# Decay differences by DMA-broadcast running sums, and the next tile's key product and turning moved ahead, in a hybrid decoder layer

**Profile.** How to read it: one execution, slowest core, us unless ns; L and a number is a source line. 1 busy time by engine, 2 the same in 40 slices (tenths; PEclk the granted TensorE clock), 3 DMA queues, 4 the chain that set the end, 5 groups by cost and what they waited for, 6 DMA issues and landing times. The chain is left out here.

```text
span 1696.8 us, 30477 instructions; the slowest of 8 cores (1666.2 to 1696.8 us)
## 1 busy us (share of the span) xinstructions
PE 1322.0 (78%) x10618; PEld 819.0 (48%) x10618; DVE 917.0 (54%) x1526; ACT 790.9 (47%) x1484; POOL 753.6 (44%) x725
## 2 busy tenths in 40 slices
PE   3877888898827888889888988873993198888882
PEld 1344434454425555555555555541672165565651
DVE  1854776777736666666565666652572034344442
ACT  1433444454426666665656666651330144444431
POOL 4734645555513333333343333431774116565645
PEclk8988999999959999999999999996995599899986
DMA  9904122311124334333333221115223976878750
GB/s 144 167 21 102 48 53 63 72 44 32 34 65 101 76 101 89 89 87 94 77 101 94 51 63 39 39 38 141 87 75 117 324 267 231 303 273 289 283 198 25
DMA packets 65073, 195.02 MB, mean 115 GB/s; under 512 B 7712, under 2 KB 33440, under 8 KB 58528
## 3 DMA queue, kind: packets, MB, share of 16 engines
q0 software_dynamic: 19680, 129.30, 28.9%
q1 hardware_dynamic: 45248, 63.78, 11.9%
HBM read 206.86 MB, written 69.36 MB: 163 GB/s over the span
## 5 line engine op out<-in xcount | busy, mean ns | idle before, releaser
L391 DVE SCALAR_TENSOR_TENSOR acc<-raw,cw,acc 128x512 f32<-128x512 f32 (+1 forms) x288 | 256.9, 895 | 141.3 <-ACT acc L343 106.1
L915 ACT ACTIVATE PT<-bank 128x512 bf16<-128x512 f32 x288 | 172.2, 598 | 112.9 <-PE bank L811 99.0
L1055 POOL TENSOR_TENSOR A<-A,beta 128x512 bf16<-128x512 f32 x32 | 33.2, 1036 | 375.4 <-DVE A L958 375.4
L267 PE MATMUL bank<-xT,wsl 128*128 128x512 bf16 (+1 forms) x768 | 173.2, 375 | 30.2 <-DMA wsl<-w_sl 20.4
L1272 PE MATMUL bank<-exT,W 128*128 128x256 bf16 x1408 | 172.9, 280 | 0.0
L1272 PEld LDWEIGHTS bank<-exT,W 128*128 128x128 bf16 x1408 | 140.3, 101 | 33.2 <-issue 6.8
L1484 DVE TENSOR_TENSOR t<-bank,sg 128x512 f32<-128x512 f32 x44 | 29.9, 681 | 217.3 <-PE bank L1272 217.3
L969 DVE CAST Bk<-bank 128x512 bf16<-128x512 f32 x128 | 88.2, 689 | 86.4 <-PE bank L718 86.3
L1284 PE MATMUL bank<-W,he 128*128 128x512 bf16 x352 | 96.3, 423 | 41.3 <-DVE he L1488 41.3
L267 PEld LDWEIGHTS bank<-xT,wsl 128*128 128x128 bf16 x768 | 77.3, 104 | 105.7 <-issue 55.9
L806 PE MATMUL bank<-qT,kT 128*128 128x256 bf16 x576 | 112.7, 277 | 12.7 <-ACT PT L915 12.6
(11 more groups left out here) (263 smaller groups left out, 2857.0 us busy)
## 6 DMA issues: line engine op xcount, KB each, us to landing
s_we<-w_e POOLq DMA_DIRECT2D x16, 1536.0 KB, 11.0
s_hx<-c_pad SPq DMA_DIRECT2D x11, 1032.0 KB, 7.0
hin<-s_hx SPq DMA_DIRECT2D x11, 1032.0 KB, 16.1
xT<-xT POOLq DMA_DIRECT2D x8, 1024.0 KB, 10.7
xt<-x_own SPq DMA_DIRECT2D x16, 512.0 KB, 4.0
wsl<-w_sl POOLq DMA_DIRECT2D x20, 256.0 KB, 40.6
s_kn<-qc SPq DMA_DIRECT2D x32, 128.0 KB, 1.8
s_vc<-vc SPq DMA_DIRECT2D x32, 128.0 KB, 1.8
```

What stands on the lines that cost most here:

```text
L267: ins = pe.matmul(bk[:, 0:n], lhsT=wsl[slice_of(u)][:, c, :], rhs=x[:, c, t0:t0 + n], start=(c == 0), stop=(c == 7))
L391: ins = dve.scalar_tensor_tensor(out=acc[m][:, 0:w], in0=raw[m][:, k:k + w], scalar=cw[:, comp_of(u), k:k + 1], in1=acc[m][:, 0:w], op0=AL ...
L915: act.activation(out=PT[u % 3][:], in_=S[:], func=AF.Exp, scale=SCALE)._wait_ge(t_sc, u + 1).then_inc(t_ex, 1)
```

**Timings so far.**

| what | value |
|---|---|
| time, median of 3 runs | 1696.64 us (1690.6 to 1696.73) |
| the profiled execution's own time | 1698.39 us |
| its span, slowest core | 1696.8 us |
| spans of the 8 cores | 1666.2 to 1696.8 us |
| PE busy | 1322.0 us, 78% |
| DVE busy | 917.0 us, 54% |
| ACT busy | 790.9 us, 47% |
| POOL busy | 753.6 us, 44% |

**Computes.**

```python
g = jnp.cumsum(g, axis=-1)                       # in each chunk of 64
decay = jnp.exp(jnp.where(incl, g[..., :, None] - g[..., None, :], -jnp.inf))
a_mat = jnp.where(strict, jnp.einsum('bhncd,bhnsd->bhncs', k_beta, k) * decay, 0.0)
lhs = a_mat + jnp.eye(DN_CHUNK, dtype=f32)
w_c = lax.linalg.triangular_solve(lhs, k_beta * jnp.exp(g)[..., None], ...)
u_c = lax.linalg.triangular_solve(lhs, v_beta, ...)
qk = jnp.einsum('bhncd,bhnsd->bhncs', q, k) * decay
q_dec = q * jnp.exp(g)[..., None]
k_dec = k * jnp.exp(g[..., -1:] - g)[..., None]

def step(state, inp):
    qk_c, qd_c, wc, uc, kd_c, gl_c = inp
    v_new = uc - jnp.einsum('bhck,bhkv->bhcv', wc, state)
    o_c = jnp.einsum('bhck,bhkv->bhcv', qd_c, state) + jnp.einsum('bhcs,bhsv->bhcv', qk_c, v_new)
    state = state * gl_c[..., None, None] + jnp.einsum('bhck,bhcv->bhkv', kd_c, v_new)
    return state, o_c
```

**Modification.** The mask product of the prologue also gives the running sums: one copy stays as columns (`Gc`), and one turned copy (`Gt`) is written to DRAM and read back for each tile, broadcast over the 128 partitions (`GR`), by a DMA. GpSimd makes `Gc - GR` and adds the causal mask, now f32; ScalarE takes exponentials of it (`Dm`), and in owned tiles also of `GR` itself (`EG`), with which GpSimd makes `QD`. The product with `ones` and `DG` is gone. Beta goes into `Db` on GpSimd ahead of the key product, so that VectorE makes `A0` in one operation. The turning of the next tile's keys and values, with VectorE's three scalings, goes into round 7, the key product with `A0` into round 8, and the other steps of `prep` move up by one round. Declarations of semaphores and the renaming of buffers are left out here.

```diff
+    C.s_gr = nc.dram_tensor('s_gr', [NTL * NH, 128], F32, kind="Internal").ap()
...
-    m['c_nmask'] = f(np.where(M2, 0.0, -BIG))
+    m['c_nmask'] = f(np.where(M2, 0.0, -1e30))
...
-    nmask = sb('nmask', [128, 128], BF16)
+    nmask = sb('nmask', [128, 128], F32)
...
-    GM = f2('GM', [128, NH, 128], F32)
+    GR = f2('GR', [128, 512], F32)
...
+    Gc, Gt = sp1, sp2
...
         @block.tensor
...
+            def turn(t):
+                b, ts_ = t // 2, slice((t % 2) * 128, (t % 2 + 1) * 128)
+                pe.wait_ge(ld[b % 3], 32 * (b // 3 + 1))
+                if t:
+                    pe.wait_ge(d_y, 5 * t)
+                for h in range(NH):
+                    pe.transpose(H2_bf[:, hs(h)], kn[b % 3][:, h, ts_], C.ident_bf[:])
+                    ins = pe.transpose(H2_bf[:, 512 + h * 128:640 + h * 128], vc[b % 3][:, h, ts_], C.ident_bf[:])
+                ins.then_inc(p_tr, 1)
...
+            def keys(t):
+                K, ts_ = kn[(t // 2) % 3], slice((t % 2) * 128, (t % 2 + 1) * 128)
+                if t:
+                    pe.wait_ge(d_bb, 4 * t)
+                for h in range(NH):
+                    ins = pe.matmul(H1[:, hs(h)], lhsT=K[:, h, ts_], rhs=K[:, h, ts_], start=True, stop=True)
+                ins.then_inc(p_kk, 1)
...
             def prep(t, r):
...
-                K, VC, Q = kn[b % 3], vc[b % 3], qn[(b // 2) % 2]
+                K, Q = kn[b % 3], qn[(b // 2) % 2]
...
                 if r == 0:
-                    pe.wait_ge(g_gm, t + 1)
...
-                    pe.matmul(H0[:], lhsT=M1, rhs=GM[t % 2][:].rearrange("p h k -> p (h k)"), start=True, stop=False)
-                    pe.matmul(H0[:].rearrange("p (h k) -> p h k", h=NH), lhsT=C.ident_bf[:], rhs=nmask[:].unsqueeze(1).to_broadcast([128, NH, 128]),
-                              start=False, stop=True).then_inc(p_d, 1)
-                    pe.wait_ge(ld[b % 3], 32 * (b // 3 + 1))
-                    if t and owned(t - 1):
-                        pe.wait_ge(d_qd, local(t - 1) + 1)
-                    for h in range(NH):
-                        ins = pe.matmul(H1[:, hs(h)], lhsT=K[:, h, ts_], rhs=K[:, h, ts_], start=True, stop=True)
-                    ins.then_inc(p_kk, 1)
-                    if t:
-                        pe.wait_ge(d_y, 5 * t)
-                    for h in range(NH):
-                        pe.transpose(H2_bf[:, hs(h)], K[:, h, ts_], C.ident_bf[:])
-                        ins = pe.transpose(H2_bf[:, 512 + h * 128:640 + h * 128], VC[:, h, ts_], C.ident_bf[:])
-                    ins.then_inc(p_tr, 1)
-                elif r == 1:
-                    pe.wait_ge(g_a, t + 1)
+                    pe.wait_ge(d_a0, t + 1)
...
-                elif r <= 6:
-                    k = r - 2
+                elif r <= 5:
+                    k = r - 1
                     if k == 0:
...
-                    if k == 4 and owned(t):
-                        pe.wait_ge(g_dg, o + 1)
-                        pe.matmul(H1[:], lhsT=ones[:], rhs=DG[:], start=True, stop=True).then_inc(p_eg, 1)
-                elif r == 7:
+                elif r == 6:
...
-                else:
+                elif r == 7:
...
+                    if t + 1 < NTL:
+                        turn(t + 1)
+                elif t + 1 < NTL:
+                    keys(t + 1)
...
             def scan(t, r):
...
-                            pe.wait_ge(d_qd, local(t) + 1)
+                            pe.wait_ge(g_qd, local(t) + 1)
...
+            pe.matmul(SV[:, 0:128], lhsT=gg[:].rearrange("p t h -> p (t h)"), rhs=M1, start=True, stop=True).then_inc(c_gtr, 1)
...
-            pe.wait_ge(c_one, 1)
-            pe.wait_ge(k_nmask, 16)
+            pe.wait_ge(c_gr, 1)
...
+            turn(0)
+            keys(0)
             for i, (t, r) in enumerate(rounds):
...
         @block.scalar
...
+            def decay(t):
+                if t:
+                    act.wait_ge(g_db, t)
+                    if owned(t - 1):
+                        act.wait_ge(g_dq, local(t - 1) + 1)
+                act.activation(out=Dm[:], in_=GR[t % 2][:], func=AF.Exp)._wait_ge(g_z, 2 * t + 2).then_inc(e_dm, 1)
...
+            def grown(t):
+                o = local(t)
+                if o:
+                    act.wait_ge(g_qd, o)
+                act.activation(out=EG[:], in_=GR[t % 2][:], func=AF.Exp)._wait_ge(lg[t % 2], 16 * (t // 2 + 1)).then_inc(e_eg, 1)
...
             def prep(t, r):
...
                 if r == 0:
-                    act.activation(out=Dm[:], in_=H0[:], func=AF.Exp)._wait_ge(p_d, t + 1).then_inc(e_dm, 1)
-                elif r == 1:
...
-                elif r <= 6:
-                    k = r - 2
+                elif r <= 5:
+                    k = r - 1
...
                     if k == 0 and owned(t):
...
-                elif r == 8:
+                elif r == 7:
...
+                if r == 3 and t + 1 < NTL and owned(t + 1):
+                    grown(t + 1)
+                if r == 6 and t + 1 < NTL:
+                    decay(t + 1)
...
             def scan(t, r):
...
+            act.activation(out=Gc[:].rearrange("p t h -> p (t h)"), in_=H0[:, 0:128], func=AF.Copy).then_inc(c_gc, 1)
+            act.wait_ge(c_sp, 3)
+            act.activation(out=Gt[:].rearrange("p t h -> p (t h)"), in_=SV[:, 0:128], func=AF.Copy)._wait_ge(c_gtr, 1).then_inc(c_gr, 1)
...
+            decay(0)
             for i, (t, r) in enumerate(rounds):
...
         @block.vector
...
+            def scaled(t):
+                sl, kt = t % 2, heads(H2_bf[:, 0:512])
+                dve.tensor_tensor(out=heads(XW[:]), in0=kt, in1=cols(bw[:, t, :]), op=ALU.mult)._wait_ge(p_tr, t + 1)
+                dve.tensor_tensor(out=heads(KD[sl][:]), in0=kt, in1=cols(ex[:, 1, t, :]), op=ALU.mult)
+                dve.tensor_tensor(out=heads(VB[sl][:]), in0=heads(H2_bf[:, 512:1024]), in1=cols(betar[:, t, :]), op=ALU.mult).then_inc(d_sc, 1)
...
+            def decayed(t):
+                dve.wait_ge(g_db, t + 1)
+                dve.tensor_tensor(out=A0[:], in0=H1[:], in1=Db[:], op=ALU.mult)._wait_ge(p_kk, t + 1).then_inc(d_a0, 1)
...
             def prep(t, r):
-                b, sl, o = t // 2, t % 2, local(t)
-                ts_ = slice((t % 2) * 128, (t % 2 + 1) * 128)
-                if r == 0:
-                    dve.wait_ge(e_dm, t + 1)
-                    if t:
-                        dve.wait_ge(g_a, t)
-                    dve.tensor_tensor(out=A1[:], in0=H1[:], in1=Dm[:], op=ALU.mult)._wait_ge(p_kk, t + 1).then_inc(d_a1, 1)
-                    kt = heads(H2_bf[:, 0:512])
-                    dve.tensor_tensor(out=heads(XW[:]), in0=kt, in1=cols(bw[:, t, :]), op=ALU.mult)._wait_ge(p_tr, t + 1)
-                    dve.tensor_tensor(out=heads(KD[sl][:]), in0=kt, in1=cols(ex[:, 1, t, :]), op=ALU.mult)
-                    dve.tensor_tensor(out=heads(VB[sl][:]), in0=heads(H2_bf[:, 512:1024]), in1=cols(betar[:, t, :]), op=ALU.mult).then_inc(d_sc, 1)
-                elif r == 1 and owned(t):
+                sl, o = t % 2, local(t)
+                if r == 0 and owned(t):
...
-                elif 2 <= r <= 7:
-                    k = r - 2
+                elif 1 <= r <= 6:
+                    k = r - 1
...
-                    if k == 4 and owned(t):
-                        dve.tensor_tensor(out=heads(QD[sl][:]), in0=heads(H1[:]), in1=qn[(b // 2) % 2][:, :, ts_], op=ALU.mult)._wait_ge(p_eg, o + 1).then_inc(d_qd, 1)
+                elif r == 7 and t + 1 < NTL:
+                    scaled(t + 1)
+                elif r == 8 and t + 1 < NTL:
+                    decayed(t + 1)
...
             def scan(t, r):
...
-            dve.memset(ones[:], 1.0).then_inc(c_one, 1)
...
+            scaled(0)
+            decayed(0)
             for i, (t, r) in enumerate(rounds):
...
         @block.gpsimd
...
-            def decay(t):
-                if t > 1:
-                    pool.wait_ge(p_d, t - 1)
-                pool.tensor_tensor(out=GM[t % 2][:], in0=M2.unsqueeze(1).to_broadcast([128, NH, 128]), in1=cols(gg[:, t, :]), op=ALU.mult).then_inc(g_gm, 1)
+            def between(t, part):
...
+                gr = GR[t % 2]
+                if part == 0:
+                    if owned(t):
+                        pool.wait_ge(e_eg, local(t) + 1)
+                    pool.tensor_tensor(out=heads(gr[:]), in0=cols(Gc[:, t, :]), in1=heads(gr[:]), op=ALU.subtract)._wait_ge(lg[t % 2], 16 * (t // 2 + 1)).then_inc(g_z, 1)
+                else:
+                    pool.tensor_tensor(out=heads(gr[:]), in0=heads(gr[:]), in1=nmask[:].unsqueeze(1).to_broadcast([128, NH, 128]), op=ALU.add)._wait_ge(g_z, 2 * t + 1).then_inc(g_z, 1)
...
+            def decay_beta(t):
+                if t:
+                    pool.wait_ge(d_a0, t)
+                pool.tensor_tensor(out=heads(Db[:]), in0=heads(Dm[:]), in1=cols(beta2[:, t, :]), op=ALU.mult)._wait_ge(e_dm, t + 1).then_inc(g_db, 1)
...
             def prep(t, r):
...
-                if r == 0:
```

(69 more changed lines are left out.)

**Outcome.** Run time went down by 4.7%.

The changed kernel takes 1614.18 us (median of 4 runs, 1612.94 to 1618.41) beside 1695.4 us for the kernel before (median of 4); the ratio of the two as estimated from the runs is 0.9534, 95% interval 0.9508 to 0.956. The forecast was 1662 us with a range that began at 1640, so the kernel gained 81 us where 34 were forecast.

What follows compares the result with a forecast made beforehand. The prediction took TensorE to bound the stage running recurrence and attention together (142.81 of 160 us busy). 39 + 20 - 27 gave -32, with the rest about -34 us: 1662 us, range 1640 to 1686.

Steps and rivals of the forecast that it cites:

- Removed products: On TensorE: the f32 running-sum and mask products go in every tile, the growth product in 16 owned tiles; 39 us gained.
- Shorter chain to `A0`: From keys to A0: scaling by beta leaves the chain, so TensorE's 20.3 us of waiting for GpSimd's A0 go.
- Moved steps: Between the next tile's turning and its A0: VectorE needs 2.7 us, TensorE has 2.0; new wait 0.85 us a tile, 27 in all.
- The added work: New GpSimd and ScalarE work runs a tile ahead of its use on engines about half busy; priced at nothing.
- The longer preparation: Before the first tile: a write to DRAM and a read back beside the gating work, adding perhaps 0 to 3 us.
- The strongest way to a slower kernel: ScalarE's exponentials late, its squares waiting for VectorE's sum behind A0: TensorE loses 1.4 us a tile, 1707 us; slower: 0.07.

**Why the prediction was wrong.**

**The main cause of the gain** is that the decay's exponential and beta no longer stand between TensorE's own product and TensorE's next use of it. In the kernel before, each tile began with a product on TensorE, an exponential on ScalarE, a multiplication on VectorE and one on GpSimd that gave the tile's first matrix `A0`, and TensorE then waited for the end of that row. With the same rounds and the same amount of TensorE work, but the exponential and beta done a tile ahead, the stretch from the first to the last of the 32 tiles (mean of eight cores, one execution of each kernel) fell from 617.9 to 576.8 us, 41 of the 80 us gained. Taking the products off TensorE gave 30 us more (to 546.8), moving the key product and the turning the last 9 (to 538.0). As ratios of the whole time to the kernel before: 0.9758 (0.971 to 0.9805), 0.9596 (0.9557 to 0.9636) and 0.9534 (0.9508 to 0.956). The forecast had +20, +39 and -27 us for these three.

**Removed products, forecast 39 us: the mechanism was right, the size too high.** From start to start they took 0.91 and 0.21 us a tile, and 0.21 us more in owned ones; with the steps of a tile in their old rounds, taking them away was worth 30.0 us, and put back into the changed kernel, unread, they cost 19.9 us. The missing part in the old rounds can be mostly the clock: with the products in place the granted clock was 0.995, without them 0.980. With the two levels of 1.2 and 2.4 GHz that is 3% of 550 us, 16 us more at the lower level, which costs up to 8 us. By this reading the products, by keeping TensorE busy, paid a part of their own price. The Trainium skill's page "FP8 and Floating Point Precision", section "TensorE Precision Notes", has true FP32 go through the array in four passes. The trace agrees, with 0.91 us for the f32 product beside 0.21 us for the bf16 one of as many columns.

**Shorter chain to `A0`, forecast 20 us: mis-sized, the new decay at equal TensorE work gave 41.** The forecast took one line of the waits, TensorE's 20.3 us for GpSimd's result, and had them go because the scaling by beta leaves the chain. That line names only the last link. With beta put back on GpSimd behind the key product and only the exponential done ahead, the stretch was 585.3 us: beta's place is worth 8.5 us, and the other 32.6 us came with the exponential's. That the exponential leaves the row was no step of the forecast. The 32.6 us are measured with what comes with it: the sum of decay and identity on GpSimd a tile ahead, and one operation of VectorE in an owned tile moved to GpSimd.

Three things hung on the chain that the 20.3 us do not hold. The profile's idle time is shorter than the distance between products, 0.90 us beside 833.58 - 832.28 - 0.24 = 1.06 us in the lines below, so by distances the wait was 23 us (on core 0). The query-key matrix waited in the first squaring round for GpSimd's sum of decay and identity, which stood behind beta's scaling: 8 us on one core, 0.2 us with the chain alone shortened. And the clock: in the kernel before, stretches of 3 to 7 us at half the clock stand behind waits of 0.8 to 1.6 us in the trace. Of the ten on core 0, four stand behind the wait for `A0` and a second one right after it and five behind a wait for the attention's output from VectorE; with the chain alone shortened that core has none at all. This is one of the first kind, on core 5, where the group of four small products goes from 0.38 to 0.59 us:

```profile
832.28 0.40 PE L823 MATMUL bank<-V,PT 128*128 128x129 bf16 x4
833.58 0.38 PE L695 MATMUL bank<-ident_bf,A 128*128 128x128 bf16 x4 [0.90 <-POOL A L1055]
834.58 0.59 PE L796 MATMUL bank<-ident_bf,yk 128*128 128x128 bf16 x4 [0.61 <-POOL yk L1083]
834.96 0.63 PE L806 MATMUL bank<-qT,kT 128*128 128x256 bf16 x2
```

The mean granted clock of the tiles was 0.971 before and 0.995 with the chain alone shortened: 36 and 6 us at the lower level, so up to 15 us of time. The forecast had read the clock in one stretch (0.98) and priced it at nothing. 23, 8 and up to 15 us make up to 46 us beside the 41 measured. With the key product and the turning moved into the last two rounds of the kernel before, its chain left as it was, the wait for `A0` grew to up to 1.6 us and the clock was 0.919. The Trainium skill's page "TensorE: Matmul & The Clock Gate" tells, under "A second HAM failure mode: psum-queue depth-cycling", of a kernel in which TensorE idled shortly and often between groups of matmuls and its clock went to and fro between the two levels. The trace agrees: with the wait for `A0` in tile after tile the mean clock was 0.971, and 0.919 where that wait was longer; without it 0.995.

**Moved steps, forecast as a loss of 27 us: wrong in sign, this is the step that failed most.** The wait that was forecast is there, and its size was right: TensorE loses 23 us in the round of the key product and 6 us for `A0`, 29 us on one core. But without the moves two rounds, with four small products each, wait 30 us on that core, mostly for the ring of scores, exponential and scores through one bank, and the forecast subtracted the new wait without looking for the old one in its place. Doubling the small products of these rounds in the kernel before, 14 us of added work, left the tile stretch at 617.9 us: that time was idle. So 29 us stand in the place of 30, and the new wait costs nothing. What the moves gained lies in another wait: in the fifth squaring round TensorE waited 0.32 us a tile for the inverse's sum, 10 us in all, before and with the new decay in the old rounds alike, and with all steps a round earlier that wait is gone. Measured, the moves were worth 8.8 us of the stretch. In the ratios of the whole to the kernel before that is 0.9596 without the moves against 0.9534 with them, whose intervals overlap a little, so a loss of 27 us is ruled out and the gain itself is small.

**The added work, priced at nothing, shows no cost, but was not tested by itself.** The broadcast of the sums, 32 times 256 KB with 5.5 us to landing, and the added work on GpSimd and ScalarE ran ahead of their use, and no run takes them away. The longer preparation, forecast at 0 to 3 us, does not show: the stretches before the first tile's end (507.6 and 508.5 us) differ by less than the cores do. The three terms of the forecast add up to -32 us and the preparation adds time, so 2 us of its -34 have no source.

**The strongest way to a slower kernel** in the forecast, exponentials late behind the squares, did not come in the changed kernel: the scores waited 15.7 us for exponentials, 11.9 us before (slowest cores). With the key product and the turning moved in the kernel before, it was to be seen in one tile, as a wait of 1.23 us.

**The parts do not add in any order.** Moving the key product and the turning alone made the kernel before slower, 1728.59 us and a ratio of 1.022 (1.0199 to 1.0241), while the chain still set the length of the tile's first round: work taken from beside the chain lengthened the wait for it, by distances from 23 to 43 us on one core. With the chain gone, the moves of the changed kernel, which also put the other steps a round earlier, did not.

Open: how much of the slowdown of the moves alone is due to the place of its scalings, 7 us of what the products put back into the changed kernel cost less than their length, and how the clock's part divides from the waits that come with it, since no run changes the clock by itself.

**What to carry to other kernels.**

When a step moves off a row of engines that hand on to each other, size the gain by the distance from product to product over a whole tile, not by the one wait that the profile names: that line names the last link (beta on GpSimd, worth 8.5 us here), and the gain can lie in another one (32.6 us here). Look up the granted clock of the whole stage too, not of one stretch. Before subtracting a new wait, look at what waits in the same place now: a round that already idles takes added work for nothing. And shorten the chain before moving work out from beside it: here the second without the first gave a slower kernel.

**What the runs showed of the hardware.**

Adding work went with a higher mean clock of TensorE: putting the products back into the changed kernel moved it from 0.986 to 0.996 in the tiles. The doubled small products went with 0.979 beside 0.971 at an unchanged 617.9 us, a step no larger than the cores of one trace differ (0.95 to 0.98 before).

In the kernel before, half-clock stretches of 3 to 7 us stood behind waits of 0.8 to 1.6 us. The length of a single wait does not tell whether one comes: with the chain alone shortened, waits of up to 1.6 us for the attention's output were left, 27 on one core, and the mean clock was 0.995.

A DMA that broadcasts 2 KB to 128 partitions, 256 KB in all, landed in 5.5 us (median of 32, 3.0 to 16.7) in the middle of the stage. On one and the same core the DMA share of 500 us of the stage went from 0.39 to 0.47 and the rate from 81 to 101 GB/s, and VectorE's sums into `Yk` took 683 ns before and after.
